# A small matmul over all 128 columns ahead of each group of column-tiled matmuls in an expert loop

## What was changed

A helper issues one float32 matmul with the 128x128 identity as the stationary operand and its first 4 columns streamed, into bank 7, whose contents nobody reads. It is called twice in every block: after the wait for the block's tokens, ahead of the W1 matmuls, and ahead of the W2 matmuls. Each uses all four 32-column tiles at once. That is 64 such matmuls in 32 blocks.

```diff
+        def level():
+
+            pe.matmul(bank[7][:, 0:4], ident, ident[:, 0:4], start=True, stop=True, skip_group_check=True)
+
...
                 pe.wait_ge(s_xt, 2 * NG * i + (NG * q + NG))
+                level()
                 for k in range(NK - LATE):
...
+                level()
                 for r, f in ((0, 0), (1, 0), (0, 1), (2, 0), (1, 1), (2, 1)):
```

## The computation

```python
def expert_block(args):
    xb, e = args
    hh = xb @ w1[e] + b1[e]                       # (tokens, 1024) @ (1024, 2048)
    x_glu = jnp.minimum(hh[..., ::2], SWIGLU_LIMIT)
    x_lin = jnp.clip(hh[..., 1::2], -SWIGLU_LIMIT, SWIGLU_LIMIT)
    act = x_glu * jax.nn.sigmoid(SWIGLU_ALPHA * x_glu) * (x_lin + 1.0)
    return act @ w2[e] + b2[e]                    # (tokens, 1024) @ (1024, 1024)
...
x = x + jnp.concatenate([a, g], axis=-1) @ w_out[l]     # attention and gated linear attention, before the experts
x = x + _moe(_rmsnorm(x, norm2_g[l]), router_w[l], router_b[l], moe_w1[l], moe_b1[l], moe_w2[l], moe_b2[l])
```

## Baseline

| what | value |
|---|---|
| median of 3 runs | 1400.83 us (1400.51 to 1402.08) |
| the profiled execution | 1399.93 us, span 1398.2 us |
| TensorE busy with matmuls | 1334.4 us, 95% |
| VectorE, ScalarE, GpSimd busy | 38%, 16%, 25% |
| queue that loads the weights | 431.92 MB, 74.3% of 16 DMA engines' span |
| granted TensorE clock, mean | 0.986 |

### One profiled run, no edit

The page is one execution under the profiler, slowest core; times in us unless marked ns, Lnnn a source line. Parts: engine busy times, 40 slices in busy tenths (PEclk is TensorE's granted clock), DMA queues, the critical chain, the costliest instruction groups (busy, mean ns, idle before and its releaser), DMA issues.

```text
span 1398.2 us, 32897 instructions
## 1 busy us (share of the span) xinstructions
PE 1334.4 (95%) x13669; PEld 562.8 (40%) x13669; DVE 530.3 (38%) x1340; ACT 221.5 (16%) x445; POOL 345.2 (25%) x486
## 2 busy tenths in 40 slices
PE   7999999999699999999999999999999999999993
PEld 3444456555234433333344333333434433333331
DVE  2052453524444333333443333344443333333344
ACT  3052254424010010000000100000000000000002
POOL 1000000023422333222223332222223333222222
PEclk9999999999799999999999999999999999999997
DMA  9310000581999989999999999999999999999953
GB/s 324 113 64 1 27 27 1 194 349 61 378 386 415 419 355 417 416 412 414 414 416 417 417 413 415 413 414 416 417 418 416 415 415 411 410 410 411 412 220 128
DMA packets 62470, 454.04 MB, mean 325 GB/s; under 512 B 15443, under 2 KB 24471, under 8 KB 37868
## 3 DMA queue, kind: packets, MB, share of 16 engines
q1 hardware_dynamic: 40812, 431.92, 74.3%
q0 software_dynamic: 19760, 17.60, 5.9%
q10 hardware_dynamic: 1872, 4.18, 0.9%
HBM read 443.75 MB, written 19.05 MB: 331 GB/s over the span
## 4 chain that ended last, share of the span: by engine, by line
PE 69%; DMA 26%; DVE 2%; ACT 1%; issue 1%; POOL 1%; SPq 0%; DVEq 0%; POOLq 0%
PE bank L808 26%; DMA mem<-in_w 25%; PE bank L815 20%; PE bank L549 6%; PE bank L542 6%; PE bank L715 4%; PE bank L640 1%; PE bank L591 1%; PE bank L678 1%; PE bank L630 1%; PE bank L685 1%; DMA mem<-sum_d 1%; PE bank L729 0%; DMA mem<-in_x 0%; PE bank L613 0%
## 5 line engine op out<-in xcount | busy, mean ns | idle before, releaser
L808 PE MATMUL bank<-mem 128*32 128x512 f32 x6144 | 666.6, 593 | 9.5 <-DVE mem L1492 9.5
L808 PEld LDWEIGHTS bank<-mem 128*32 128x32 f32 x6144 | 194.1, 110 | 462.4 <-issue 456.9
L815 PE MATMUL bank<-mem 128*32 128x256 f32 x6144 | 340.2, 379 | 13.1 <-DMA mem<-in_w 13.1
L815 PEld LDWEIGHTS bank<-mem 128*32 128x32 f32 x6144 | 192.5, 110 | 168.8 <-DMA mem<-in_w 25.3
L1538 DVE TENSOR_TENSOR mem<-bank,mem 128x512 f32<-128x512 f32 x96 | 63.6, 663 | 459.8 <-PE bank L808 459.8
L967 POOL DMA_INDIRECT sum_d<-mem x96 | 152.9, 1593 | 18.2 <-issue 18.2
L1160 ACT ACTIVATE mem<-mem 128x256 f32<-128x256 f32 x96 | 43.2, 450 | 665.4 <-DVE mem L1539 665.4
L955 POOL COPY mem<-mem 128x3 f32 x32 | 6.7, 210 | 565.3 <-issue 565.3
L905 POOL DMA_INDIRECT mem<-hn_d,mem x102 | 106.4, 1043 | 32.4 <-issue 32.3
L1562 DVE TENSOR_TENSOR mem<-bank,mem 128x256 f32<-128x256 f32 x96 | 40.6, 423 | 141.4 <-PE bank L815 141.4
L1166 ACT ACTIVATE mem<-mem 128x256 f32<-128x256 f32 x96 | 48.7, 508 | 266.6 <-DVE mem L1562 266.6
(11 more groups left out here) (205 smaller groups left out, 669.4 us busy)
## 6 DMA issues: line engine op xcount, KB each, us to landing
mem<-in_w SPq DMA_DIRECT2D x192, 2048.0 KB, 25.0
mem<-in_w_in SPq DMA_DIRECT2D x6, 2048.0 KB, 13.2
mem<-in_w_out SPq DMA_DIRECT2D x1, 4096.0 KB, 14.6
mem<-rel_d ACTq DMA_DIRECT2D x8, 448.0 KB, 5.3
mem<-in_x SPq DMA_DIRECT2D x4, 512.0 KB, 5.6
hn_d<-mem SPq DMA_DIRECT2D x4, 512.0 KB, 3.2
sum_d<-mem SPq DMA_DIRECT2D x4, 512.0 KB, 4.3
mem<-sum_d SPq DMA_DIRECT2D x4, 512.0 KB, 5.7
```

What stands on the lines that cost most here:

```text
L808: m = pe.matmul(bank[r][GR * j:GR * (j + 1), :], XT[:, r, k, :], W1[q][:, k, 512 * j:512 * (j + 1)], start=k == 0, stop=k == NK - 1)
L815: m = pe.matmul(bank[3 + r][GR * j:GR * (j + 1), 0:256], ATT[:, r, 2 * f2 + c, :], W2[:, 2 * f2 + c, 256 * j:256 * (j + 1)], start=f2 == 0 ...
```

## Measured

The edit cost 0.83% of the run time.

| | before | after |
|---|---|---|
| median of 8 runs | 1400.92 us (1400.51 to 1402.08) | 1412.82 us (1412.28 to 1413.21) |
| profiled execution | 1399.93 us, span 1398.2 us | 1413.24 us, span 1411.5 us |
| ratio after / before | | 1.0083, 95% interval 1.0072 to 1.0094 |

The kernel became 11.9 us slower, and the interval of the ratio lies clear of 1.

What follows compares the result with a forecast made beforehand. The prediction took TensorE to bound the loop up to about 894 us, then the weight loads. Twelve small matmuls at 0.25 us reach the end as 3.0 us; it expected 1404.5 us, between 1401.2 and 1414 us.

Steps and rivals of the forecast that it cites:

- Two limits meet: TensorE early, the loads late.: In the loop, TensorE sets the pace to about 894 us at 30.96 us a block, then weight loads at 32.1 us.
- Within a stage there is nothing to win.: In the W1 and W2 stages: each already runs without a gap, so no gain there.
- One small matmul costs 0.25 us, 0.15 to 0.45 likely.: At each of 64 added matmuls: 0.22 us for a short full-width matmul, with draining and refilling column tiles 0.25 us.
- What stays below the pace of the loads only shortens waits, and 12 small matmuls count.: Ten small matmuls before the load gap near 519 us and two after the last awaited load reach the end: 3.0 us.
- Above 0.31 us all 64 count, less the 16 us of stall.: In the loop, the loads stop being the limit if small matmuls cost more; at 0.4 us each, 9.6 us lost.
- The way to the other side, a small matmul that hides behind the switch of stages at 0.1 us or less.: At the stage switch: the added matmul is hidden, and the time is 1402 us, no change.

## Looking back

### Why the prediction was right in its direction, and short by two thirds

The main cause of the measured outcome: each small matmul costs TensorE 0.45 us, since it has to change from 32-column tiles to the full width and back. That lifts a block of TensorE's work from 30.96 to 31.86 us and makes TensorE the limit to the end. Of the 64 x 0.45 = 29 us, 16 to 17 us replace time in which TensorE had waited for weights before, and the rest is the loss, 11.9 us. The most likely time given was 1404.5 us, 3.7 us above before. The 1412.8 us lie inside the range of 1401.2 to 1414 us, but only just: its end answers to a price of 0.45 us, the upper end of what had been called likely.

- *Two limits meet: TensorE early, the loads late.* Right. The kernel before took 1385.0 us instead of 1401.9 us with 1 MB of a block's 12.6 MB of weights left out of its loads; no wait for weights was left, and blocks stayed at 30.96 us to the end.
- *Within a stage there is nothing to win.* Right. The stages kept their length or grew by 0.14 us; none became shorter.
- *One small matmul costs 0.25 us, 0.15 to 0.45 likely.* This is the term that was mis-sized: 0.45 us, the upper end. The 0.22 us for a short full-width matmul were right: a second one behind the first added 0.22 us. The row that gave them stood among other full-width matmuls, though, so it held no switch, and only 0.03 us were added for draining and refilling the tiles. The runs show 0.23 us for that: 0.10 us ahead of the small matmul or in it, and 0.14 us in the stage behind. With four 32-column matmuls in its place, same weights and same columns, a group cost 0.06 us and the time did not change (ratio 0.9998).
- *What stays below the pace of the loads only shortens waits, and 12 small matmuls count.* The mechanism was right, but it holds for a price below 0.31 us, and the likeliest case was put there. With only the small matmul ahead of W1, so 0.45 us a block (as two at 0.225 us would cost), the kernel was in that case: four waits for W2 were left of 14, and it lost 1.9 us (0.6 to 3.2), not half of the 11.9 us.
- *Above 0.31 us all 64 count, less the 16 us of stall.* Right, and this was the case that came. With 0.45 us the formula gives 64 x 0.45 - 16 = 13 us; the two traces differ by 13.3 us, and the medians by 11.9 us. With lighter loads in both kernels, where the 16 us play no part, they differ by 28.7 us. That TensorE is the limit at 31.86 us a block, while the loads need 32.1 us, looks odd, and is a matter of the loads' lead. From the gap in the loads near 519 us on, in block 4, the loads fall back in each block by what TensorE's time for it is short of 32.1 us, and TensorE begins to wait once their lead is used up: at 30.96 us a block first in block 17, at 31.08 us (the four narrow matmuls) in block 18, at 31.41 us (one wide matmul a block) in block 25. By all three the lead is 13 to 14 us, an estimate (12 x 1.14, 13 x 1.02, 20 x 0.69). At 31.86 us the loads fall back 0.24 us a block, so the 27 blocks that are left use up half of the lead, and the waits never come.
- *The way to the other side, a small matmul that hides behind the switch of stages at 0.1 us or less.* It did not happen at full width. It is what the four narrow ones do, at 0.06 us a group.

That the 0.23 us are a drain and a refill rests on three observations: the small matmul's weight load starts 0.84 us behind the last one ahead of it, where the usual distance is 0.31 us; a full-width load among full-width matmuls has no such delay (0.24 us); and the price comes once for one or for two of them. How it splits inside the array was not measured.

### What to carry to other kernels

Price an added matmul with its neighbours: between matmuls of another tile width it costs its own time and a switch both ways, here 0.23 us on top of 0.22 us, while the same work cut into the neighbours' tile width cost 0.06 us. Where two limits lie close, here 30.96 and 32.1 us for a block, write the sum for both sides of the crossing and ask where the uncertain price lies against it: half of this change lost 1.9 us, all of it 11.9 us, and twice as many matmuls 25.7 us. The crossing is not where the two times for a block are equal: the limit that starts with a lead must first use it up, and a loop of 32 blocks may end before that.

### What the runs showed of the hardware that had not been expected

The granted clock of TensorE is 0.50 when the loop starts, which is 1.2 of 2.4 GHz, after some 10 us in which TensorE had almost nothing to do, and when it rises differs from execution to execution. The windows view in steps of 2 us, first before, then after:

```profile
368.00:370.00 2.00, 2.00 (x16) 0.45 (x12) 1.93 (x3) 0.00 (x0) 1.70 (x2) 0.67 1.00 426
370.00:372.00 2.00, 2.00 (x24) 0.53 (x20) 1.80 (x7) 0.00 (x0) 1.81 (x3) 1.00 0.98 414
```

```profile
368.00:370.00 2.00, 2.00 (x16) 0.52 (x12) 1.93 (x3) 0.00 (x0) 1.70 (x2) 0.50 0.93 393
370.00:372.00 2.00, 2.00 (x16) 0.47 (x12) 1.79 (x7) 0.00 (x0) 1.82 (x3) 0.56 1.04 442
```

In the first the full clock is there from 370 us on, in the second only from about 372 us on. In the seven profiles the W1 stage of block 0 took 22.3 to 23.6 us: 22.42 us before, 23.41 us with the change, but 22.89 us with the change and lighter loads, and 23.60 us with the four narrow matmuls, whose total did not differ from before. So this 1 us seems to go with the execution, and it is part of the 13.3 us between the two traces. Ten executions of the kernel of the change bear that out: five took 1412.28 to 1412.56 us, all at a mean granted clock of 0.986, and five took 1413.09 to 1413.24 us, four of them at 0.985.
